# Where and when x is loaded: residual stream during the merge, start-up loads by turns

**Profile.** One profiled execution on the slowest core, in us unless ns is written; L12 is line 12 of the kernel. 1 busy time (PEld: TensorE's weight loads), 2 busy tenths in 40 slices (PEclk: granted clock), 3 DMA queues, 4 the chain that ended last, 5 costly groups with the idle time before them and its releaser, 6 DMA issues.

```text
span 966.8 us, 14989 instructions; the slowest of 8 cores (956.9 to 966.8 us)
## 1 busy us (share of the span) xinstructions
PE 938.6 (97%) x4984; PEld 456.4 (47%) x4984; DVE 449.6 (47%) x558; ACT 271.6 (28%) x548; POOL 253.1 (26%) x294
## 2 busy tenths in 40 slices
PE   7799899999999999999999999999999999999995
PEld 5544345544445434444444444444444444444442
DVE  3479754422223248526318225521632362156787
ACT  4563634322222224310110110011011101156444
POOL 1046453443333421010100110010310350038333
PEclk9899999999999999999999999999999999999998
DMA  9925653076222499662142442062926520026433
GB/s 267 316 89 137 100 56 33 14 108 75 28 28 28 54 213 281 117 77 23 16 62 22 65 45 22 1 82 28 150 36 78 63 47 1 1 33 145 139 136 132
DMA packets 138891, 80.93 MB, mean 84 GB/s; under 512 B 118895, under 2 KB 121583, under 8 KB 138800
## 3 DMA queue, kind: packets, MB, share of 16 engines
q0 software_dynamic: 77312, 38.35, 29.2%
q1 hardware_dynamic: 61360, 41.36, 16.3%
q10 hardware_dynamic: 144, 0.26, 0.1%
HBM read 87.71 MB, written 9.50 MB: 101 GB/s over the span
## 4 chain that ended last, share of the span: by engine, by line
PE 89%; DMA 5%; DVE 2%; issue 2%; POOL 1%; ACT 1%; DVEq 0%; POOLq 0%; SPq 0%; ACTq 0%
PE psum L90 89%; DMA t<-xp 3%; DVE t L90 2%; ACT t L90 1%; DMA t<-w_pool_up 1%; POOL t L90 1%; POOL t L118 0%; DVEq L140 0%; DVEq L101 0%; POOLq L140 0%; SPq L118 0%; ACTq L101 0%; POOLq L101 0%; POOLq L117 0%; SPq L117 0%
## 5 line engine op out<-in xcount | busy, mean ns | idle before, releaser
L90 PE MATMUL psum<-t,t 128*128 128x512 bf16 (+2 forms) x4856 | 928.9, 354 | 15.8 <-DVE t L90 11.0
L90 PEld LDWEIGHTS psum<-t,t 128*128 128x128 bf16 x4856 | 446.8, 99 | 497.6 <-issue 24.5
L90 DVE TENSOR_TENSOR t<-psum,t 128x1024 f32<-128x1024 f32 (+5 forms) x375 | 315.5, 844 | 464.5 <-PE psum L90 421.4
L90 ACT ACTIVATE t<-psum 128x512 f32<-128x512 f32 (+6 forms) x288 | 149.9, 533 | 575.3 <-PE psum L90 572.4
L90 POOL TENSOR_TENSOR t<-t,t 128x1 f32<-128x1 f32 (+4 forms) x93 | 109.5, 1186 | 232.4 <-DVE t L90 176.4
L118 POOL DMA_DIRECT2D t<-w_ffn_in x44 | 38.8, 890 | 339.7 <-PE psum L90 339.5
L90 ACT ACTIVATE t<-t 128x1024 bf16<-128x1024 f32 (+6 forms) x160 | 97.4, 620 | 80.1 <-DVE t L90 60.8
L90 DVE SCALAR_TENSOR_TENSOR t<-t,t,t 128x512 f32<-128x512 f32 (+3 forms) x84 | 92.9, 1116 | 22.7 <-POOL t L90 9.9
L90 POOL TENSOR_TENSOR t<-t 128x526 f32<-128x526 f32 (+10 forms) x51 | 55.0, 1079 | 89.2 <-ACT t L90 84.1
L90 DVE TENSOR_TENSOR t<-t,t 128x1024 f32<-128x1024 f32 (+3 forms) x20 | 21.6, 1080 | 2.2 <-DVE t L90 0.3
L90 ACT ACTIVATE t<-t,t 128x512 f32<-128x512 f32 (+2 forms) x21 | 14.0, 680 | 25.2 <-DVE t L90 25.2
(11 more groups left out here) (15 smaller groups left out, 19.9 us busy)
## 6 DMA issues: line engine op xcount, KB each, us to landing
t<-w_ffn_in POOLq DMA_DIRECT2D x44, 256.0 KB, 5.4
t<-xp SPq DMA_DIRECT2D x16, 512.0 KB, 12.7
t<-w_in SPq DMA_DIRECT2D x16, 512.0 KB, 14.6
t<-xp POOLq DMA_DIRECT2D x16, 512.0 KB, 5.4
yp<-t SPq DMA_DIRECT2D x16, 512.0 KB, 2.7
t<-w_in POOLq DMA_DIRECT2D x16, 256.0 KB, 5.9
t<-w_ffn_out POOLq DMA_DIRECT2D x4, 1024.0 KB, 10.4
t<-w_o POOLq DMA_DIRECT2D x1, 2048.0 KB, 16.5
```

Of the source, the lines that this page charges most:

```text
L90: fn = (lambda eng, meth=meth, kw=kw: getattr(eng, meth)(**kw))
```

**Starting point.**

| | before |
|---|---|
| time, median of 3 runs | 968.3 us (966.61 to 968.33) |
| the profiled execution's own time / its span (core 7) | 968.34 / 966.8 us |
| spans of cores 0 to 7 | 956.9, 963.3, 958.7, 965.3, 957.4, 961.6, 959.2, 966.8 us |
| TensorE busy, core 7 | 938.6 us (97%) |
| chain that ended last, core 7 | PE 89%, DMA 5%, DVE 2%, issue 2% |
| TensorE busy in the stretch 345 to 360 us: core 0, core 3, core 7 | 15.00, 13.33, 13.03 us |
| granted clock in that stretch: core 0, core 3, core 7 | 1.00, 1.00, 0.89 |

**Reference program.**

```python
def layer(x, p_l, ...):
    hn = rmsnorm(x, g_mix)
    z = hn @ w_in                     # columns: u, b, c, h (512 each), two gates (1024 each)
    ...
    pool_out = pool_branch(u, ...)
    conv_out = conv_branch(bg, cg, hv, ...)      # b * conv3(c * h)
    merged = sigmoid(gp) * (pool_out @ w_pool_up) + sigmoid(gc) * (conv_out @ w_conv_out)
    x = x + merged @ w_o
    hn = rmsnorm(x, g_ffn)
    gu = hn @ w_ffn_in
    x = x + (silu(gu[..., :D_FF]) * gu[..., D_FF:]) @ w_ffn_out
    x = x + sigmoid(rmsnorm(x, g_ple) @ w_ple_gate) * (p_l @ w_ple)
    return x
```

**Patch.** The second load of x no longer goes through `xin5`. It goes on SyncE's queue straight into the tile's own place in `x_res`, and VectorE adds the product in place. The tiles' places are permuted by `SG`, so that ten of them lie in space that is free once m = 1 is done. Tiles 0 to 9 are loaded during m = 3 to 7, two for each m, each gated on a block of the previous m; tiles 10 to 16 are issued on the same queue after the merge. All later uses of `x_res` follow `SG`.

In the start-up, H's quarters 0 to 2 and x5 to x7 are issued by turns instead of x5, x6, x7 and then H. The arithmetic follows: one quarter of h on block 0, then the norm of one x tile, then c of block 1 on 128 tokens (before: 256 at a time), with the copies out of PSUM in pieces of 128. H's quarters are all cast on VectorE (before: two there, two on ScalarE).

```diff
+    SG = list(range(4, 13)) + [16, 13, 14, 15, 0, 1, 2, 3]
...
-    for t in range(5, 8):
-        x_load(t)
-    for i in range(4, 16):
+    for i in range(3):
+        wf_load(4 + i)
+        x_load(5 + i)
+    for i in range(7, 16):
         wf_load(i)
...
-    n_step("a", 5)
-    n_step("b", 5, "dve")
+    wf_cast(H + 0, "dve")
     n_c(4, 4)
...
     for g in range(4):
-        mmg("c", g, 1, 0, 256)
-    wf_cast(H + 0, "dve")
-    g_c(0, 1, 0, 256)
-    n_c(6, 4)
...
+        g_c(g, 0)
+    for j in range(4):
+        mmp("h", j)
+        if j < 3:
+            n_step("a", 5 + j)
+            n_step("b", 5 + j, "dve")
+        for g in range(4):
+            mmg("c", g, 1, 128 * j, 128)
+        for g in range(4):
+            g_c(g, 1, 128 * j, 128)
+        if j < 3:
+            wf_cast(H + j + 1, "dve")
+            n_c(5 + j, 4)
...
+    def xr_load(t, gate=()):
+        em.dma("sp", x_res[:, SG[t], :], xtile(t), Dxr[t], reads=list(gate), writes=[Rx[t]])
+
+    for t in range(10):
+        Rx[t].inherit(*Rwp, *Ru, *Rv, *Rt, Rctm, Rctv, Rwgf, *Rxn1, *Rs4[14:])
     for m in range(2, 8):
+        if m >= 3:
+            xr_load(2 * m - 6, [Rm[m - 1][0]])
+            xr_load(2 * m - 5, [Rm[m - 1][3]])
         sl = s4_slots()
...
-        em.op("dve", "tensor_tensor", dict(out=x_res[:, t, :], in0=psum[:, b0:b0 + 2, :].rearrange("p a b -> p (a b)"),
-                                           in1=xin5[t % 4][:, :], op=ALU.add),
-              reads=[Rps[b0], Rps[b0 + 1], Rxin5[t % 4]], writes=[Rx[t]])
-        s5_x(t + 4)
+        em.op("dve", "tensor_tensor", dict(out=x_res[:, SG[t], :], in0=psum[:, b0:b0 + 2, :].rearrange("p a b -> p (a b)"),
+                                           in1=x_res[:, SG[t], :], op=ALU.add),
+              reads=[Rps[b0], Rps[b0 + 1]], writes=[Rx[t]])
 
     w_issue()
     em.dma("sp", gfb[:, :], g_ffn.partition_broadcast(128), Dgfb, writes=[Rgfb])
-    for t in range(4):
-        s5_x(t)
+    for t in range(10, NT):
+        xr_load(t)
```

More of the change, by code:

```diff
@@ L304, in build_nc @@
     o = C0 + 17408
[L305 to L308, removed]
     xn5 = []
@@ L314, in build_nc @@
     gfb, o = sbt(C0, [128, D], F32)
-    for i in range(2):
-        t_, o = sbt(o, [128, D], F32)
-        xin5.append(t_)
     junk5, o = sbt(o, [128, D], BF16)
@@ L925, in build_nc @@
     n_step("b", 4, "dve")
-    n_step("a", 5)
-    n_step("b", 5, "dve")
+    wf_cast(H + 0, "dve")
     n_c(4, 4)
[L929 to L937, removed]
-    for g in range(4):
-        mmg("c", g, 1, 0, 256)
-    wf_cast(H + 0, "dve")
-    g_c(0, 1, 0, 256)
-    n_c(6, 4)
[L943 to L955, removed]
+    for g in range(4):
+        g_c(g, 0)
[11 more added lines that the diff above has]
+            n_c(5 + j, 4)
     for t in range(8, 16):
         Rh[t].inherit(*Rsg[H:H + 4])
-    for g in range(4):
-        g_c(g, 1, 256, 256)
     wf_cast(U + 0, "act")
@@ L1140, in build_nc @@
     em.dma("pool", wo_sb[:, :, :], w_o.rearrange("(k p) n -> p k n", p=128), Dwo, writes=[Rwo])
+    Dxr = [em.newsem("dxr%d" % i) for i in range(NT)]
+    def xr_load(t, gate=()):
+        em.dma("sp", x_res[:, SG[t], :], xtile(t), Dxr[t], reads=list(gate), writes=[Rx[t]])
+    for t in range(10):
+        Rx[t].inherit(*Rwp, *Ru, *Rv, *Rt, Rctm, Rctv, Rwgf, *Rxn1, *Rs4[14:])
     for m in range(2, 8):
+        if m >= 3:
+            xr_load(2 * m - 6, [Rm[m - 1][0]])
+            xr_load(2 * m - 5, [Rm[m - 1][3]])
         sl = s4_slots()
@@ L1145, in build_nc @@
         w_done(*sl)
-    Rxin5 = [Res() for _ in range(4)]; Dxin5 = [em.newsem("dxin5%d" % i) for i in range(4)]
     Rxn5 = [Res() for _ in range(4)]
@@ L1151, in build_nc @@
     allpo = [Rpo[k][tb] for k in range(4) for tb in range(5)]
-    for r_ in Rxin5[0:2] + Rxn5:
+    for r_ in Rxn5:
         r_.inherit(*allco)
-    for r_ in Rxin5[2:4] + [Rj5, Rgfb]:
+    for r_ in [Rj5, Rgfb]:
         r_.inherit(*allpo)
[L1156 to L1161, removed]
+    for t in range(10, NT):
+        Rx[t].inherit(*(Rs4 + Rwp + Ru + Rv + Rt + Rwf + [Rctm, Rctv, Rwgf] + Rxn1))
     def s5_a(t):
@@ L1180, in build_nc @@
             s5_a(k)
-            st5[k] = norm_stat(x_res[:, k, :], Rx[k], junk5, Rj5)
+            st5[k] = norm_stat(x_res[:, SG[k], :], Rx[k], junk5, Rj5)
         if k >= 1:
@@ L1185, in build_nc @@
             em.op("dve", "reciprocal", dict(out=rs, in_=ms), reads=[Rms], writes=[Rrs])
-            em.op("dve", "scalar_tensor_tensor", dict(out=xn5[t % 4][:, :], in0=x_res[:, t, :], scalar=rs, in1=gfb[:, :],
+            em.op("dve", "scalar_tensor_tensor", dict(out=xn5[t % 4][:, :], in0=x_res[:, SG[t], :], scalar=rs, in1=gfb[:, :],
                                                       op0=ALU.mult, op1=ALU.mult),
@@ L1193, in build_nc @@
         for tb in range(5):
-            Ract[fl][tb].inherit(*allpo, Rgfb, Rj5, *Rxin5[2:4])
+            Ract[fl][tb].inherit(*allpo, Rgfb, Rj5)
     Rsg6 = [Res(), Res()]; Rxn6 = [Res() for _ in range(4)]; Rj6 = Res()
     for r_ in Rsg6 + Rxn6 + [Rj6]:
-        r_.inherit(*allco, *Rxin5[0:2], *Rxn5)
+        r_.inherit(*allco, *Rxn5)
     Rwfo = [Res(), Res()]; Dwfo = [em.newsem("dwfoa"), em.newsem("dwfob")]
@@ L1261, in s6_out @@
               lambda k, half, wi=wi: wfo[wi][:, k, half * 512:(half + 1) * 512], [Rwfo[wi]], nf)
-        em.op("dve", "tensor_tensor", dict(out=x_res[:, t, :], in0=psum[:, b0:b0 + 2, :].rearrange("p a b -> p (a b)"),
-                                           in1=x_res[:, t, :], op=ALU.add),
+        em.op("dve", "tensor_tensor", dict(out=x_res[:, SG[t], :], in0=psum[:, b0:b0 + 2, :].rearrange("p a b -> p (a b)"),
+                                           in1=x_res[:, SG[t], :], op=ALU.add),
               reads=[Rps[b0], Rps[b0 + 1]], writes=[Rx[t]])
@@ L1277, in s6_norm_steps @@
                 if 0 <= k - 1 < NT:
-                    st6[k - 1] = norm_stat(x_res[:, k - 1, :], Rx[k - 1], junk6, Rj6)
+                    st6[k - 1] = norm_stat(x_res[:, SG[k - 1], :], Rx[k - 1], junk6, Rj6)
                 t = k - 2
@@ L1282, in s6_norm_steps @@
                     em.op("dve", "reciprocal", dict(out=rs, in_=ms), reads=[Rms], writes=[Rrs])
-                    em.op("pool", "tensor_tensor", dict(out=xn6[t % 4][:, :], in0=x_res[:, t, :], in1=rs.to_broadcast([128, D]), op=ALU.mult),
+                    em.op("pool", "tensor_tensor", dict(out=xn6[t % 4][:, :], in0=x_res[:, SG[t], :], in1=rs.to_broadcast([128, D]), op=ALU.mult),
                           reads=[Rx[t], Rrs], writes=[Rxn6[t % 4]])
@@ L1333, in s7_b @@
         em.op("dve", "tensor_tensor",
-              dict(out=x_res[:, t, cs], in0=x_res[:, t, cs], in1=tt7[i][:, cs], op=ALU.add),
+              dict(out=x_res[:, SG[t], cs], in0=x_res[:, SG[t], cs], in1=tt7[i][:, cs], op=ALU.add),
               reads=[Rtt7[i][h] for h in rr], writes=[Rx[t]] if t != LAST else [Rxl[h0]])
@@ L1343, in s7_c1 @@
         Rms = Res(); Rrs = Res()
-        em.op("act", "activation", dict(out=junk[:, :], in_=x_res[:, t, :], func=AF.Square, scale=1.0 / 32.0, accum_out=ms),
+        em.op("act", "activation", dict(out=junk[:, :], in_=x_res[:, SG[t], :], func=AF.Square, scale=1.0 / 32.0, accum_out=ms),
               reads=[Rx[t]], writes=[Rjunk, Rms])
@@ L1350, in s7_c2 @@
         rs, Rrs = s7rs[t]
-        em.op("dve", "scalar_tensor_tensor", dict(out=x_res[:, t, :], in0=x_res[:, t, :], scalar=rs, in1=gfin[:, :],
+        em.op("dve", "scalar_tensor_tensor", dict(out=x_res[:, SG[t], :], in0=x_res[:, SG[t], :], scalar=rs, in1=gfin[:, :],
                                                   op0=ALU.mult, op1=ALU.mult),
               reads=[Rrs, Rgfin], writes=[Rx[t]])
-        em.dma("sp", ytile(t), x_res[:, t, :], Dyo[t % 8], reads=[Rx[t]], final=True)
+        em.dma("sp", ytile(t), x_res[:, SG[t], :], Dyo[t % 8], reads=[Rx[t]], final=True)
     for k in range(NT):
@@ L1374, in last_sq @@
         cs = slice(h * 512, (h + 1) * 512)
-        em.op("act", "activation", dict(out=junk[:, cs], in_=x_res[:, LAST, cs], func=AF.Square, scale=1.0 / 32.0, accum_out=msl[h]),
+        em.op("act", "activation", dict(out=junk[:, cs], in_=x_res[:, SG[LAST], cs], func=AF.Square, scale=1.0 / 32.0, accum_out=msl[h]),
               reads=[Rxl[h]], writes=[Rjunk, Rml[h]])
@@ L1391, in build_nc @@
         cs = slice(h * 512, (h + 1) * 512)
-        em.op("dve", "scalar_tensor_tensor", dict(out=x_res[:, LAST, cs], in0=x_res[:, LAST, cs], scalar=rsl, in1=gfin[:, cs],
+        em.op("dve", "scalar_tensor_tensor", dict(out=x_res[:, SG[LAST], cs], in0=x_res[:, SG[LAST], cs], scalar=rsl, in1=gfin[:, cs],
                                                   op0=ALU.mult, op1=ALU.mult),
               reads=[Rrs, Rgfin, Rml[h]], writes=[Rxl[h]])
-        em.dma("sp" if h == 0 else "act", ytile(LAST)[:, cs], x_res[:, LAST, cs], Dyo[(LAST + 3 * h) % 8], reads=[Rxl[h]], final=True)
```

(1 more changed line is left out.)

**Estimate beforehand.** TensorE was taken to set the end nearly everywhere. Stage 5 was to give 3.2 us and the start-up zero, give or take 2 us: 968.3 - 3.2 = 965.1 us, range 962.0 to 967.8 us.

**After the run.** Faster: a run takes 0.82% less time than it did.

The kernel takes 960.2 us (median, 959.28 to 960.3) against 968.3 us before: the ratio is 0.9918, with a 95% interval of 0.9901 to 0.9935, so 6.3 to 9.6 us less. The profiled execution took 960.16 us, its span is 958.3 us. That is outside the forecast range of 962.0 to 967.8 us, on the good side. Times here are medians over all executions of a kernel; ratios and intervals count only those in which no die ran at a lower clock.

What follows compares the result with a forecast made beforehand.

Steps and rivals of the forecast that it cites:

- Stage 5: Start of stage 5: core 7's 1.97 us gap and lower clock (about 1.65 us) both go; maximum falls some 3.2 us.
- Start-up, the sum: Start-up: earlier dense stretch against lower clock, narrower products, more copies, transpose waits and later casts; zero, give or take 2 us.
- The begin: Start-up: TensorE gets H0 right behind x4 and starts its dense stretch some 3.5 us before 32.19 us.
- The clock: Start-up: TensorE's dense stretch starts at the lower clock all the same, 0.83 in the kernel before.
- The narrow products: Start-up, c of block 1: 128 products at about 66 ns replace 64 at 107 ns, 1.6 us more.
- Copies and transposes: Start-up: sixteen copies replace eight on ScalarE, and each turn waits for a transpose and its copy; no separate size.
- ScalarE: Start-up: U's casts on ScalarE now follow the last copies of c; no separate size.
- The way to slower: Start-up: holes in TensorE's work keep half clock through 17 us (5.6 us more), plus 1.6 us: 972.3 us; slower, chance 0.10.

Runs made afterwards that it cites:

- The filled runs: 72 unused identity products in three TensorE start-up waits: added to the kernel before, 965.6 us (0.9988); added to stage 5's part alone, 961.4 us (0.9925).

**Why the prediction was right and wrong.**

The main cause of the measured 8.1 us is two gains of about 4 us each that add up. With the second load of x moved ahead of stage 5 alone, the kernel took 963.6 us (ratio 0.9960 to the kernel before). With the start-up's loads and arithmetic by turns alone, it took 964.1 us (0.9959). The forecast had the first and counted the second as zero. The second came with a clock of 1.00, instead of 0.82 to 0.93, through the start-up's c and h products, and with an earlier begin of these products: b of block 0, the product by which the start-up is timed here, began 3.7 us earlier with the whole change.

**Stage 5: right.** The forecast said that TensorE's wait of 1.97 us for the second load of x and the lower clock behind it would both go, and that the slowest core would gain 3.2 us. That part alone gained 3.9 us (interval 2.7 to 5.0), with the granted clock at 1.00 in 345 to 360 us on all cores and TensorE's work behind its wait for w_pool_up (a weight of the merge) down from 849.7 us (core 7 before) to 846.2 us (core 3, the slowest of that run).

**Start-up, the sum: the step that failed.** The forecast let TensorE's dense stretch begin 3.5 us earlier, kept its clock low, set four costs against the earlier begin (narrower products, more copies, a wait for a transpose in each turn, casts on ScalarE), of which only the products had a price (1.6 us), and counted the whole as zero. With the start-up's part alone the kernel gained about 4 us. Term by term:

**The begin: right.** The stretch was to begin 3.5 us before 32.19 us, at 28.7 us. On that core (7) the eight transposes of tile 4 still come at 28.14 us (28.13 before), but the products now follow them at 28.85 us without a wait.

**The clock: wrong.** The forecast said "it starts at the lower clock all the same". In the kernel before, TensorE of core 7 came out of three waits of 1.53, 1.19 and 1.66 us with two runs of eight transposes, 0.61 us each, between them, and the granted clock in 32 to 49 us was 0.83. The first two of these waits:

```profile
28.13 0.61 PE L90 MATMUL psum<-t,t 128*128 128x128 bf16 x8 [1.53 <-DVE t L90]
29.93 0.61 PE L90 MATMUL psum<-t,t 128*128 128x128 bf16 x8 [1.19 <-DVE t L90]
```

After the change one wait of 1.26 us is left on that core, the turns follow each other without a gap, and the clock is 1.00 on every core. How much the clock alone is worth was measured by putting 72 unused products into those three waits of the kernel before: the clock rose to 1.00 and b of block 0 began 2.3 us earlier, at 63.1 instead of 65.4 us (medians of the eight cores). That is 2.3 of the 3.7 us by which the whole change moves this point; the other 1.4 us are put down to the earlier begin. The split into these two is by subtraction, and no run has the early begin at the low clock on all cores; one core of the run with the start-up's part alone fell to 0.95, and its b of block 0 came 1.5 us later than that of a core at 1.00.

**The narrow products: a term mis-sized.** The forecast took 66 ns for a product of 128 columns, from 1.06 us for 16, and so 1.6 us more for 128 of them. The filled runs show what that division mixes: 20, 24 and 28 such products last 1.28, 1.50 and 1.73 us, so four more cost 0.22 us, 56 ns each, and a run of them has some 0.17 us that doesn't repeat. In the turns the copies of c come 0.45 us apart, eight products each, 56 ns again; core 7 after:

```profile
32.17 0.28 ACT L90 ACTIVATE t<-psum 128x128 f32<-128x128 f32 x1 [0.17 <-PE psum L90]
32.62 0.28 ACT L90 ACTIVATE t<-psum 128x128 f32<-128x128 f32 x1 [0.17 <-PE psum L90]
```

The wide products take 109 ns, not 107: in the filled kernel before, at a clock of 1.00, copies of c on 256 tokens come 0.87 us apart, eight products each; core 1:

```profile
35.38 0.38 ACT L90 ACTIVATE t<-psum 128x256 f32<-128x256 f32 x1 [0.49 <-PE psum L90]
36.25 0.38 ACT L90 ACTIVATE t<-psum 128x256 f32<-128x256 f32 x1 [0.49 <-PE psum L90]
```

So 128 narrow ones take 7.15 us where 64 wide ones take 6.96 us: 0.2 us more, not 1.6. The Trainium skill, "TensorE: Matmul & The Clock Gate", section "Wait — 56ns, not 53.3ns?", gives 55.6 ns from start to start for 128 columns at the full clock; the trace agrees.

**Copies and transposes: no cost seen.** On core 7 the 192 products of the turns run in one piece of 16.26 us.

**ScalarE: named, not priced.** U's casts stand behind the last copies of c, as the forecast said. TensorE waits 1.52 us for them, but then begins with u at 45.93 us, 2.6 us before it used to leave c and h (48.5 us). They also stand ahead of ScalarE's work for the taps of block 0's convolution, and VectorE, which has h at 44.6 us, waits 2.22 us behind them. Core 7 after:

```profile
44.73 2.00 ACT L90 ACTIVATE t<-t 128x1024 bf16<-128x1024 f32 x2
...
47.44 1.61 DVE L90 SCALAR_TENSOR_TENSOR t<-t,t,t 128x512 f32<-128x512 f32 x2 [2.22 <-ACT t L90]
```

Even so the taps begin at 47.44 instead of 51.69 us on this core, and 1.5 to 4.8 us earlier on the eight cores. From here to block 0's b the chain that ended last runs through VectorE and ScalarE, not TensorE. Whether moving these casts would give more wasn't tried.

**The way to slower: seen in the halves.** Holes in TensorE's work, and with them a lower clock, were the feared loss. With the arithmetic by turns but the loads in their old order there is such a hole, a wait of 3.42 us for the first quarter of h's weight, and the kernel took 970.7 us (1.0033). With the loads by turns but the old arithmetic there is another, 2.87 us for x5, and it took 970.5 us (1.0016, interval 0.9987 to 1.0044, so not clearly slower), though b of block 0 came 1.6 us later. Either order alone makes the engine wait for what the other would have brought.

**What is left.** In the profile after, the three slowest cores (5, 6 and 2) are those that wait longest where w_pool_up is first used, at about 100 us (3.39, 2.26 and 2.07 us), and have 0.96 in 66 to 110 us; the others wait at most 1.65 us, have 1.00 there and end up to 4.7 us sooner. On core 6 the wait is put down to VectorE, not to the load. Such waits were there before (2.80 us on core 7), and the change left them.

**What to carry to other kernels.**

A forecast for an earlier begin has to ask what the clock will do: look at the waits ahead of the dense stretch that the change removes, rather than carry the old clock over, and give either outcome a chance, since waits of one size fell out both ways here. Order of arrival and order of use are one change; either alone can be slower than both left as they were. And the price of a short instruction is the difference of two run lengths, not a run's length divided by its count.

**What the runs showed of the hardware.**

In the start-up, several short waits in a row went with a lower clock where one of the same size or longer did not: core 0 of the kernel after waits 2.34 us in one piece ahead of 29.13 us and has 1.00 in 32 to 49 us, while three waits of 1.2 to 1.7 us left 0.83 on core 7 before. This is no rule. With the start-up's part alone, one core of eight fell (0.95) after a single wait of 1.88 us, and the other seven, with waits of 1.24 to 1.69 us, did not. Later in the kernel single waits of one size fell out both ways: at the start of stage 5 before, core 7 waited 1.97 us and had 0.89 in 345 to 360 us, core 1 waited 1.96 us and had 1.00. The 3056 products behind took 605.11 us on core 7 and 603.42 us on core 1, so the fall cost 1.7 us. What decides between the two, these runs don't show.

The cores of a pair do not run alike. The view of all cores of the kernel after:

```profile
core 0: 956.6 us, clock 0.997
core 1: 953.8 us, clock 0.997
core 2: 957.7 us, clock 0.995
core 3: 953.6 us, clock 0.996
core 4: 953.8 us, clock 0.998
core 5: 958.3 us, clock 0.996
core 6: 958.3 us, clock 0.996
core 7: 955.1 us, clock 0.996
```

In each pair of neighbours (0 and 1, 2 and 3, and so on) one ends 2.8 to 4.5 us ahead of the other, and in other executions it can be the other one; in the profiled execution of the kernel before, the odd core was behind in all four. The long waits around w_pool_up (after) and for the second load of x (before) fell mostly on the core that was behind. What makes the difference within a pair wasn't tried.
